# Splitting eighteen weight tiles of a hybrid attention / state-space layer earlier, in two slots of their own

## The chip, the cores and the metric

The kernel runs on one Trainium2 chip, on all 8 NeuronCores. Each core has its own program image and its own inputs; there is no communication between cores. The time is device microseconds (us) of the slowest core. The kernel before takes 986.35 us (median of 3 runs, 985.59 to 987.03). The engines are called PE (TensorE, matrix products), DVE (VectorE), ACT (ScalarE), POOL (GpSimd) and SP (SyncE, which here only starts transfers). SBUF is the on-chip memory, PSUM the banks that PE writes.

## The reference

One layer over a sequence of 2048 tokens with 1024 channels, all in float32. From the input, an input projection makes the columns of two branches, an attention branch over windows of two 64-token chunks, and a state-space (SSD) branch with a convolution and a scan; both are projected back, merged by gates, and projected out:

```python
h = standardize(x) * (1.0 + scale[:, None, :]) + shift[:, None, :]
q, k, v, g_attn, z, xbc, dt_raw, g_merge = split_columns(h @ w_in, IN_WIDTHS)
q = partial_rotary((q + bq).reshape(bsz, seq, ATTN_HEADS, HEAD_DIM), pos)
k = partial_rotary((k + bk).reshape(bsz, seq, ATTN_KV_HEADS, HEAD_DIM), pos)
y_attn = sliding_window_sink_attention(q, k, v, sinks) * jax.nn.silu(g_attn)
y_ssd = mamba2_ssd_branch(z, xbc, dt_raw, conv_w, conv_b, dt_bias, a_log, d_skip, norm_w)
g_a, g_s = jnp.split(jax.nn.sigmoid(g_merge + b_merge), N_BRANCHES, axis=-1)
mixed = g_a * (y_attn @ w_br_attn) + g_s * (y_ssd @ w_br_ssd)
out = mixed @ w_out
res = DEEPNORM_ALPHA * x + gate[:, None, :] * out
return standardize(res) * ln_g + ln_b
```

q has 8 column tiles of 128, g_attn ("gate") 8, k and v one each: 18 tiles of 1024 x 128 weights, which is what this change is about.

## The kernel before, in words

Every core owns 256 of the 2048 tokens, but the scan needs the whole past: each core projects x, B, C and dt for four blocks of 512 tokens that end with its own (0 to 3, `NB = 4`). A block has 20 weight tiles, called x tiles (`block_tiles`: 4 groups of 5; 24 in the last block). I number them 0 to 19 in block 0, 20 to 39 in block 1, 40 to 59 in block 2. The last block also does, group by group, the core's own scan output (`own_steps`). Behind the scan comes the attention part, the "tail": the tiles k, v, then for each of two key heads (kv = 0, 1) four q tiles and four gate tiles (`own_unit`), then rounds of attention with branch and merge tiles, then the last branch, the output projection and the last normalisation.

A float32 product is made of three products of split operands (`three`, L589 to L591): high part times high part, high times low, low times high. So every weight tile of 128 x 1024 must be split once loaded:

- SP starts the load of the raw tile into one of five slots (`load`, L500), when the unit five loads earlier has released the slot.
- ACT copies it to the rounded high part (`split` on ACT, L915), POOL subtracts to get the low part (`split` on POOL, L1843), in place of the raw one. Both do this three loads ahead (`next_split`, `AHEAD = 3`).
- PE waits for the low part (`split_slot`) and does 24 products for the unit.

The x tiles are needed in all four blocks. In block 0 they are split as above, and the two parts are stored to a buffer in HBM, `w_parts` (`store`, L509). In blocks 1 to 3 SP loads the two parts ready split (`load`, L497), two transfers of 512 KB each instead of one, and ACT and POOL have nothing to do for them (`ready_split`).

The order on every engine is the order of the program text; there is no scheduler. What a q tile does, in the tail: PE makes the projection; ACT (`rope_in`) first splits the next weight tile, then adds the bias (`rf`, L1145), then makes the high part (`rf_hi`, L1148); DVE makes the low part (`rf_lo`, L1654); PE multiplies both with a permutation (`partners`, L815 and L816), which stands behind the next tile's projection; DVE multiplies with the sines (`rb`, L1661), POOL with the cosines (`ra`, L1939), and DVE adds (`qbuf`, L1749). For k the last step is four additions on half the partitions each (`kz`, L1675). In the x tiles the chain is: PE projects; ACT applies the last tap of the convolution from PSUM (L1057) and the tanh of the tile before (L969); DVE the three other taps (L1414) and the gating of the tile before (L1443, both inputs in SBUF), and takes over what PE has transposed of the tile before that (`take`, L1479). PE transposes (L644) a tile once its gating is there and the previous transposed one has been taken.

## Time and profile before

| what | value |
|---|---|
| time, median of 3 runs | 986.35 us |
| time of the profiled execution | 987.66 us |
| its span on the slowest core (core 4) | 985.8 us |
| spans of the 8 cores | 974.3 to 985.8 us |
| PE busy | 890.8 us (90%) |
| DVE busy | 690.3 us (70%) |
| ACT busy | 388.4 us (39%) |
| POOL busy | 391.8 us (40%) |
| weight splits on ACT (L915) | 106, mean 1054 ns |
| weight splits on POOL (L1843) | 106, mean 2478 ns |
| transfers on SP's queue | 164.80 MB, 49.8% of 16 DMA engines |

The busy figures are sums over the whole span. POOL's busy share over time has a hole: the page's line for POOL, in 40 equal slices, is `2644965400012100022105642634625675685652`; from slice 9 to slice 19, blocks 1 and 2 of the scan, POOL is almost idle, because there the weights come ready split. PE's line is `0378999999999999999999899899899979989975`: full from slice 5 on, with dips in the last block and in the tail.

### The profile page before, as it was taken

How to read it: one execution, taken by the hardware profiler on the slowest of the kernel's cores; microseconds unless marked ns; L12 is line 12 of the kernel's file. 1: busy time of each engine (PE TensorE's matmuls, PEld its weight loads, DVE VectorE, ACT ScalarE, POOL GpSimd, SP SyncE). 2: the span in 40 equal slices, each digit the busy share in tenths (PEclk: the TensorE clock that was granted, in tenths of full speed). 3: DMA queues.
4: the chain of work that ended last, by engine and by line, in shares of the span. 5: the costliest groups of instructions: out<-in, count | busy, mean ns of one | idle time of the engine just before them, and what ended most of it. 6: DMA issues, size and time to landing. Idle time of an engine off the chain costs nothing. (4 is left out here: it accounts for less than half of the span.)

```text
span 985.8 us, 13458 instructions; the slowest of 8 cores (974.3 to 985.8 us)
## 1 busy us (share of the span) xinstructions
PE 890.8 (90%) x4888; PEld 748.7 (76%) x4888; DVE 690.3 (70%) x1164; ACT 388.4 (39%) x711; POOL 391.8 (40%) x211
## 2 busy tenths in 40 slices
PE   0378999999999999999999899899899979989975
PEld 0357787777787787778777797787787769979975
DVE  5867977676765686766667527858859766988854
ACT  2455744441332332233424244325235344645441
POOL 2644965400012100022105642634625675685652
PEclk9678999999999999999999999999999999999988
DMA  8699754693442563433444474463453344444541
GB/s 274 234 310 337 251 201 179 230 310 144 171 168 95 203 224 136 163 134 128 150 154 136 124 242 129 136 214 122 140 209 107 108 150 124 134 137 128 167 135 54
DMA packets 53009, 169.88 MB, mean 172 GB/s; under 512 B 5040, under 2 KB 14544, under 8 KB 51408
## 3 DMA queue, kind: packets, MB, share of 16 engines
q1 hardware_dynamic: 44576, 164.80, 49.8%
q10 hardware_dynamic: 8368, 4.23, 1.6%
q8 instruction: 39, 0.64, 0.3%
q14 instruction: 26, 0.21, 0.1%
HBM read 146.96 MB, written 22.05 MB: 171 GB/s over the span
## 5 line engine op out<-in xcount | busy, mean ns | idle before, releaser
L1843 POOL TENSOR_TENSOR w_lo<-w_raw,w_hi 128x1024 fp32r<-128x1024 f32 x106 | 261.7, 2478 | 277.1 <-ACT w_hi L915 276.7
L589 PE MATMUL ubank<-h_hi,w_hi 128*128 128x512 f32 (+3 forms) x944 | 348.9, 370 | 0.0
L591 PE MATMUL ubank<-h_hi,w_lo 128*128 128x512 f32 (+3 forms) x944 | 338.4, 358 | 0.0
L590 PE MATMUL ubank<-h_lo,w_hi 128*128 128x512 f32 (+3 forms) x944 | 337.8, 358 | 0.0
L590 PEld LDWEIGHTS ubank<-h_lo,w_hi 128*128 128x128 f32 x944 | 180.6, 191 | 25.8 <-issue 2.6
L589 PEld LDWEIGHTS ubank<-h_hi,w_hi 128*128 128x128 f32 x944 | 180.4, 191 | 26.0 <-issue 2.6
L591 PEld LDWEIGHTS ubank<-h_hi,w_lo 128*128 128x128 f32 x944 | 180.0, 191 | 26.1
L1414 DVE SCALAR_TENSOR_TENSOR conv<-ubank,prm,conv 128x509 f32<-128x509 f32 (+2 forms) x192 | 143.7, 749 | 26.2 <-ACT hist L1062 19.7
L1057 ACT ACTIVATE conv<-ubank,prm 128x512 f32<-128x512 f32 x64 | 49.8, 777 | 253.5 <-PE ubank L591 253.5
L915 ACT ACTIVATE w_hi<-w_raw 128x1024 fp32r<-128x1024 f32 x106 | 110.9, 1054 | 47.5 <-PE ubank L591 35.0
L1852 POOL TENSOR_TENSOR h_lo<-hf,h_hi 128x512 fp32r<-128x512 f32 x28 | 37.7, 1348 | 187.9 <-DVE h_hi L1269 187.9
L1409 DVE TENSOR_TENSOR conv<-conv,edge 128x3 f32<-128x3 f32 x48 | 7.8, 162 | 102.5 <-ACT conv L1057 75.9
L1443 DVE SCALAR_TENSOR_TENSOR conv<-th,conv 128x512 f32<-128x512 f32 x64 | 73.8, 1154 | 0.0
L589 PE MATMUL ubank<-ys_hi,w_hi 128*128 128x256 f32 x192 | 58.2, 303 | 0.0
L591 PE MATMUL ubank<-ys_hi,w_lo 128*128 128x256 f32 x192 | 54.3, 283 | 0.0
L590 PE MATMUL ubank<-ys_lo,w_hi 128*128 128x256 f32 x192 | 54.3, 283 | 0.0
L644 PE MATMUL bank_x<-ident,conv 128*128 128x128 f32 x256 | 39.6, 278 | 14.0 <-DVE xd L1486 12.9
L658 PE MATMUL bank_o<-xw,btok 128*128 128x512 f32 x112 | 50.7, 593 | 0.0
L644 PEld LDWEIGHTS bank_x<-ident,conv 128*128 128x128 f32 x256 | 31.2, 142 | 25.6 <-issue 17.4
L1414 DVE SCALAR_TENSOR_TENSOR bc<-ubank,prm,bc 128x509 f32<-128x509 f32 (+3 forms) x60 | 41.8, 696 | 11.3 <-ACT hist L1062 6.7
L1914 POOL TENSOR_TENSOR state<-state,decb 128x512 f32<-128x512 f32 x12 | 14.3, 1195 | 74.3 <-DVE decb L1396 74.3
L1479 DVE TENSOR_TENSOR xw<-bank_x,tokw 128x512 f32<-128x512 f32 (+1 forms) x64 | 39.4, 616 | 4.2 <-PE bank_x L644 4.2
(233 smaller groups left out, 1369.8 us busy)
## 6 DMA issues: line engine op xcount, KB each, us to landing
w_raw<-w_tiles SPq DMA_DIRECT2D x106, 512.0 KB, 3.6
w_hi<-w_parts SPq DMA_DIRECT2D x60, 512.0 KB, 3.3
w_lo<-w_parts SPq DMA_DIRECT2D x60, 512.0 KB, 4.4
ada_w<-w_ada SPq DMA_DIRECT2D x12, 1024.0 KB, 17.4
w_parts<-w_hi SPq DMA_DIRECT2D x20, 512.0 KB, 2.7
w_parts<-w_lo SPq DMA_DIRECT2D x20, 512.0 KB, 4.4
xn<-x SPq DMA_DIRECT2D x4, 2048.0 KB, 14.4
csb<-cs_dram ACTq DMA_DIRECT2D x8, 512.0 KB, 5.5
```

The source lines that it names most:

```text
L589: pe.matmul(out_ap, a_hi, m_hi, start=first, stop=False)
L590: pe.matmul(out_ap, a_hi, m_lo, start=False, stop=False)
L591: return pe.matmul(out_ap, a_lo, m_hi, start=False, stop=last)
L644: mm = pe.transpose(bank_x[:, P * c:P * c + P], src[:, P * c:P * c + P], ident[:, :])
L658: mm = pe.matmul(bank_o[:, :], btok[:, pair, c, :], xw[:, c, :], start=(c == 0), stop=(c == n - 1))
L915: act.activation(w_hi[:, l % SLOTS, 0:n], w_raw[:, l % SLOTS, 0:n], ACT.Copy).then_inc(*hi_ready.done())
L1057: act.activation(conv_slot(key)[:, lo:T], bank[:, lo:T], ACT.Identity, scale=par("conv_w", 4 * ct + 3), bias=par("conv_b", ct)).then_inc(* ...
L1414: ins = dve.scalar_tensor_tensor(out[:, at:T], bank[:, at + w - 3:T + w - 3], par("conv_w", 4 * ct + w), out[:, at:T], ALU.mult, ALU.add)
L1443: dve.scalar_tensor_tensor(out_ap, th[:, n % 2, cols], 1.0, src, ALU.add, ALU.mult).then_inc(*gated.done())
L1479: ins = dve.tensor_tensor(view(xw[:, 0:n, ch]), src[:, 0:n], wide(tokw[:, b % 2, 0:n, pair], n), ALU.mult)
L1843: pool.tensor_tensor(w_lo[:, l % SLOTS, 0:n], w_raw[:, l % SLOTS, 0:n], w_hi[:, l % SLOTS, 0:n].bitcast(F32), ALU.subtract).then_inc(*lo_r ...
L1852: pool.tensor_tensor(h_lo[b % 2][:, k, :], hf[:, k % 2, :], h_hi[b % 2][:, k, :].bitcast(F32), ALU.subtract).then_inc(*hlo_ready.done())
```

## The change

The 18 tiles k, v, q and gate are split while blocks 1 and 2 of the scan run. For them there are two slots of their own, `pre_raw` and `pre_lo` (the same place, where `ys_hi` and `ys_lo` lie later) and `pre_hi` (new space). One tile is handled for every second x tile: SP loads tile i at x tile 22 + 2i, ACT copies the high part at x tile 19 + 2i, POOL subtracts the low part there, and SP stores both parts to `w_parts` at x tile 25 + 2i (SP's own program runs about five loads ahead of PE). Later, in the tail, these 18 tiles are loaded like the x tiles of blocks 1 to 3: two transfers each, no split on ACT or POOL, and PE waits for the transfers.

```diff
+PRE = [("k",), ("v",)] + [(kind, kv, j) for kv in range(KV) for kind in ("q", "gate") for j in range(4)]
+PRE_AT = {18 + 2 * i: i for i in range(len(PRE))}
+PRE_SLOTS = 2
 def ready_split(l):
     key = LOADS[l]
-    return key[0] == "x" and key[1] > 0 and key[2:] in KEPT
+    return key in PRE or key[0] == "x" and key[1] > 0 and key[2:] in KEPT
...
+        pre_raw = place("pre_raw", [P, PRE_SLOTS, KT * P], at=o_a + 16 * K)
+        pre_lo = place("pre_lo", [P, PRE_SLOTS, KT * P], F32R, at=o_a + 16 * K)
+        pre_hi = place("pre_hi", [P, PRE_SLOTS, KT * P], F32R)
...
+                    if LOADS[l] in PRE:
+                        i = PRE.index(LOADS[l])
+                        sp.wait_ge(*pre_stored[i % PRE_SLOTS].at(2 * (i // PRE_SLOTS) + 2))
...
+            def pre_load(i):
+                s = i % PRE_SLOTS
+                if i >= PRE_SLOTS:
+                    sp.wait_ge(*pre_stored[s].at(2 * (i // PRE_SLOTS)))
+                sp.dma_start(pre_raw[:, s, :], w_tiles[WTILE[PRE[i]]]).then_inc(*pre_landed[s].done())
+            def pre_store(i):
+                s = i % PRE_SLOTS
+                sp.wait_ge(*prelo_ready.at(i + 1))
+                for part, of in enumerate((pre_hi, pre_lo)):
+                    sp.dma_start(w_parts[len(KEPT) + i, part], of[:, s, :].bitcast(F32)).then_inc(*pre_stored[s].done())
...
+                if key[0] == "x":
+                    if TILE[key] - 4 in PRE_AT:
+                        pre_load(PRE_AT[TILE[key] - 4])
+                    if TILE[key] - 7 in PRE_AT:
+                        pre_store(PRE_AT[TILE[key] - 7])
...
+            def pre_high(i):
+                s = i % PRE_SLOTS
+                act.wait_ge(*pre_landed[s].at(i // PRE_SLOTS + 1))
+                act.activation(pre_hi[:, s, :], pre_raw[:, s, :], ACT.Copy).then_inc(*prehi_ready.done())
...
+                else:
+                    for s in range(PRE_SLOTS):
+                        act.wait_ge(*pre_stored[s].at(len(PRE)))
...
                     next_split(key)
+                    if n - 1 in PRE_AT:
+                        pre_high(PRE_AT[n - 1])
...
+            def pre_low(i):
+                s = i % PRE_SLOTS
+                pool.wait_ge(*prehi_ready.at(i + 1))
+                pool.tensor_tensor(pre_lo[:, s, :], pre_raw[:, s, :], pre_hi[:, s, :].bitcast(F32), ALU.subtract
+                                   ).then_inc(*prelo_ready.done())
...
                     next_split(key)
+                    if TILE[key] - 1 in PRE_AT:
+                        pre_low(PRE_AT[TILE[key] - 1])
```

The added lines move the line numbers of the program: POOL's split L1843 becomes L1892, its rotation L1939 becomes L1996, SP's load L497 becomes L518.

SP's instructions where block 1 begins, before: each pair of L497 is one x tile, L475 loads the input of block 2.

```order
L509 DMA w_parts<-w_hi 128x1024
L509 DMA w_parts<-w_lo 128x1024
L497 DMA w_hi<-w_parts 128x1024
L497 DMA w_lo<-w_parts 128x1024
L475 DMA xn<-x 128x4x1024
L497 DMA w_hi<-w_parts 128x1024
L497 DMA w_lo<-w_parts 128x1024
```

And SP's instructions at the same place now, from the load of x tile 22 on.

```order
L528 DMA pre_raw<-w_tiles 128x1024
L492 DMA xn<-x 128x4x1024
L518 DMA w_hi<-w_parts 128x1024
L518 DMA w_lo<-w_parts 128x1024
L518 DMA w_hi<-w_parts 128x1024
L518 DMA w_lo<-w_parts 128x1024
L528 DMA pre_raw<-w_tiles 128x1024
L518 DMA w_hi<-w_parts 128x1024
L518 DMA w_lo<-w_parts 128x1024
L534 DMA w_parts<-pre_hi 128x1024
L534 DMA w_parts<-pre_lo 128x1024
```

For every two x tiles (four transfers) one load and two stores have been put in, 512 KB each.

POOL's instructions from the last splits of block 0 to the end of block 1, before.

```order
L1843 TENSOR_TENSOR w_lo<-w_raw,w_hi 128x1024 x2
L1914 TENSOR_TENSOR state<-state,decb 128x512 x2
L1852 TENSOR_TENSOR h_lo_50<-hf,h_hi_49 128x512 x4
L1914 TENSOR_TENSOR state<-state,decb 128x512
L1852 TENSOR_TENSOR h_lo_50<-hf,h_hi_49 128x512 x2
```

The same stretch of POOL now.

```order
L1892 TENSOR_TENSOR w_lo<-w_raw,w_hi 128x1024 x2
L1902 TENSOR_TENSOR pre_lo<-pre_raw,pre_hi 128x1024 x2
L1971 TENSOR_TENSOR state<-state,decb 128x512
L1902 TENSOR_TENSOR pre_lo<-pre_raw,pre_hi 128x1024 x3
L1971 TENSOR_TENSOR state<-state,decb 128x512
L1907 TENSOR_TENSOR h_lo_50<-hf,h_hi_49 128x512
L1902 TENSOR_TENSOR pre_lo<-pre_raw,pre_hi 128x1024
L1907 TENSOR_TENSOR h_lo_50<-hf,h_hi_49 128x512 x2
```

The subtractions of the 18 tiles stand between the decay of the state (L1914, now L1971) and the low parts of the next block's input (L1852, now L1907).

POOL's instructions in the tail, from the last step of the scan to the second key head, before.

```order
L1881 TENSOR_TENSOR ybuf<-ybuf,zbuf 128x512
L1843 TENSOR_TENSOR w_lo<-w_raw,w_hi 128x1024
L1939 TENSOR_TENSOR ra<-rf,trg 128x320
L1946 MEMSET vw_hi 128x1280
L1946 MEMSET vw_lo 128x1280
L1843 TENSOR_TENSOR w_lo<-w_raw,w_hi 128x1024 x2
L1939 TENSOR_TENSOR ra<-rf,trg 128x256
L1843 TENSOR_TENSOR w_lo<-w_raw,w_hi 128x1024
L1939 TENSOR_TENSOR ra<-rf,trg 128x256
```

The same stretch of POOL now.

```order
L1936 TENSOR_TENSOR ybuf<-ybuf,zbuf 128x512
L1996 TENSOR_TENSOR ra<-rf,trg 128x320
L2003 MEMSET vw_hi 128x1280
L2003 MEMSET vw_lo 128x1280
L1996 TENSOR_TENSOR ra<-rf,trg 128x256 x4
L1892 TENSOR_TENSOR w_lo<-w_raw,w_hi 128x1024 x8
L1996 TENSOR_TENSOR ra<-rf,trg 128x256 x4
```

All splits between the four rotations of a key head are gone; the eight that stand between the two heads are those of the branch and merge tiles.

## Rows read from the trace of the kernel before

**Rows 1.** What PE waited for from 785 to 930 us: in total, times, longest.

```profile
PE bank_s L815 <- DVE rf_lo L1654: 8.8, 4, 6.4
PE bank_o L589 <- DVE ptb_lo L1772: 3.8, 4, 1.5
PE bank_y L815 <- DVE rf_lo L1654: 2.2, 3, 0.7
PE bank_y L815 <- DVE ys_lo L1591: 0.7, 1, 0.7
PE ubank L719 <- DVE ybuf L1583: 0.2, 1, 0.2
```

**Rows 2.** PE in order of time, 804 to 821 us: start, duration, [idle before <- releaser].

```profile
804.54 0.28 PE L591 MATMUL ubank<-h_hi,w_lo 128*128 128x256 f32 x1
...
811.18 0.58 PE L815 MATMUL bank_s<-rf_hi,partner 128*128 128x256 f32 x1 [6.35 <-DVE rf_lo L1654]
...
811.77 0.41 PE L589 MATMUL ubank<-h_hi,w_hi 128*128 128x256 f32 x1
...
816.22 0.28 PE L815 MATMUL bank_y<-rf_hi,partner 128*128 128x256 f32 x1
...
820.28 0.39 PE L815 MATMUL bank_s<-rf_hi,partner 128*128 128x256 f32 x1 [0.78 <-DVE rf_lo L1654]
```

**Rows 3.** DVE in order of time, 796 to 812 us.

```profile
801.62 0.49 DVE L1661 TENSOR_TENSOR rb<-bank_y,trg 128x320 f32<-128x320 f32 x1 [0.77 <-issue]
802.22 8.45 DVE L1675 TENSOR_TENSOR kz<-ra,rb 64x320 f32<-64x320 f32 x4
810.70 0.42 DVE L1654 TENSOR_TENSOR rf_lo<-rf,rf_hi 128x256 fp32r<-128x256 f32 x1
```

**Rows 4.** POOL in order of time, 801 to 812 us.

```profile
801.89 4.96 POOL L1843 TENSOR_TENSOR w_lo<-w_raw,w_hi 128x1024 fp32r<-128x1024 f32 x2
806.80 0.97 POOL L1939 TENSOR_TENSOR ra<-rf,trg 128x256 f32<-128x256 f32 x1
807.74 2.58 POOL L1843 TENSOR_TENSOR w_lo<-w_raw,w_hi 128x1024 fp32r<-128x1024 f32 x1
```

**Rows 5.** ACT in order of time, 816 to 821 us.

```profile
816.42 1.06 ACT L915 ACTIVATE w_hi<-w_raw 128x1024 fp32r<-128x1024 f32 x1 [3.93 <-PE ubank L591]
817.38 0.46 ACT L1145 ACTIVATE rf<-ubank,prm 128x256 f32<-128x256 f32 x1
817.87 0.42 ACT L1148 ACTIVATE rf_hi<-rf 128x256 fp32r<-128x256 f32 x1
```

**Rows 6.** DVE in order of time, 816 to 821 us.

```profile
818.32 1.90 DVE L1654 TENSOR_TENSOR rf_lo<-rf,rf_hi 128x256 fp32r<-128x256 f32 x1 [0.71 <-ACT rf_hi L1148]
```

**Rows 7.** PE in order of time, 865 to 878 us.

```profile
865.84 0.39 PE L589 MATMUL bank_o<-ptb_hi,vw_hi 128*128 128x256 f32 x1 [0.89 <-DVE ptb_lo L1772]
...
873.59 0.39 PE L815 MATMUL bank_s<-rf_hi,partner 128*128 128x256 f32 x1 [1.02 <-DVE rf_lo L1654]
...
877.70 0.39 PE L815 MATMUL bank_y<-rf_hi,partner 128*128 128x256 f32 x1 [0.74 <-DVE rf_lo L1654]
```

**Rows 8.** DVE's gating L1443 from 196 to 477 us (blocks 1 and 2): min/median/max ns.

```profile
L1443 DVE SCALAR_TENSOR_TENSOR conv<-th,conv x32: 679/681/684, 199.4 to 465.1; 128x512 f32<-128x512 f32 x32
```

**Rows 9.** The same line from 100 to 190 us (block 0).

```profile
L1443 DVE SCALAR_TENSOR_TENSOR conv<-th,conv x11: 681/2147/2403, 98.9 to 183.5; 128x512 f32<-128x512 f32 x11
```

**Rows 10.** What PE waited for from 90 to 195 us (block 0).

```profile
PE bank_x L644 <- DVE xw L1479: 0.7, 2, 0.4
```

**Rows 11.** Busy time by stretch: us, PE, PEld, DVE, ACT, POOL, PEclk, DMA share, GB/s.

```profile
196.00:477.00 281.00, 281.00 (x1300) 221.59 (x1298) 191.70 (x369) 90.15 (x184) 30.20 (x26) 1.00 0.49 171
50.00:75.00 25.00, 19.04 (x72) 13.40 (x72) 15.70 (x22) 12.66 (x19) 10.64 (x6) 0.78 1.00 319
```

**Rows 12.** PE's transposes in order of time, 239 to 247 us (block 1).

```profile
239.90 0.60 PE L644 MATMUL bank_x<-ident,conv 128*128 128x128 f32 x4
...
245.82 0.60 PE L644 MATMUL bank_x<-ident,conv 128*128 128x128 f32 x4
```

More of the change, by code:

```diff
@@ L156, with kept @@
 KEPT = {key[2:]: n for n, key in enumerate(k for k in LOADS if k[0] == "x" and k[1] == 0)}
+PRE = [("k",), ("v",)] + [(kind, kv, j) for kv in range(KV) for kind in ("q", "gate") for j in range(4)]
+PRE_AT = {18 + 2 * i: i for i in range(len(PRE))}
+PRE_SLOTS = 2
 def ready_split(l):
     key = LOADS[l]
-    return key[0] == "x" and key[1] > 0 and key[2:] in KEPT
+    return key in PRE or key[0] == "x" and key[1] > 0 and key[2:] in KEPT
+def kept(l):
+    return len(KEPT) + PRE.index(LOADS[l]) if LOADS[l] in PRE else KEPT[LOADS[l][2:]]
 SPLITS = [l for l in range(NL) if not ready_split(l)]
@@ L347, in program @@
         cs_dram = nc.dram_tensor("cs_dram", [NH, OWN], F32, kind="Internal").ap()
-        w_parts = nc.dram_tensor("w_parts", [len(KEPT), 2, P, KT * P], F32, kind="Internal").ap()
+        w_parts = nc.dram_tensor("w_parts", [len(KEPT) + len(PRE), 2, P, KT * P], F32, kind="Internal").ap()
         def par(name, n=None, m=None):
@@ L407, in program @@
         w_landed = [Signal(f"w_landed{n}", 16) for n in range(SLOTS)]
+        prehi_ready, prelo_ready = Signal("prehi_ready"), Signal("prelo_ready")
+        pre_landed = [Signal(f"pre_landed{n}", 16) for n in range(PRE_SLOTS)]
+        pre_stored = [Signal(f"pre_stored{n}", 16) for n in range(PRE_SLOTS)]
         w_stored = [Signal(f"w_stored{n}", 16) for n in range(SLOTS)]
@@ L492, in load @@
                 if ready_split(l):
-                    first = LOAD[("x", 0) + LOADS[l][2:]]
-                    sp.wait_ge(*w_stored[first % SLOTS].at(stores_of_slot(first)))
+                    if LOADS[l] in PRE:
+                        i = PRE.index(LOADS[l])
+                        sp.wait_ge(*pre_stored[i % PRE_SLOTS].at(2 * (i // PRE_SLOTS) + 2))
+                    else:
+                        first = LOAD[("x", 0) + LOADS[l][2:]]
+                        sp.wait_ge(*w_stored[first % SLOTS].at(stores_of_slot(first)))
                     for part, to in enumerate((w_hi, w_lo)):
-                        sp.dma_start(to[:, l % SLOTS, :].bitcast(F32), w_parts[KEPT[LOADS[l][2:]], part]
+                        sp.dma_start(to[:, l % SLOTS, :].bitcast(F32), w_parts[kept(l), part]
                                      ).then_inc(*w_landed[l % SLOTS].done())
@@ L1033, in finish_hi @@
                     act.wait_ge(*unit_filled.at(UNIT[("br", g - 1, KT - 1)] + 1))
+                else:
+                    for s in range(PRE_SLOTS):
+                        act.wait_ge(*pre_stored[s].at(len(PRE)))
                 for t in range(4):
```

## The prediction, made before the changed kernel was run

> **What bounds the kernel now.** I first read the busy shares in 40 slices: PE is full over the scan, so there only PE's own work counts, and POOL is almost idle in blocks 1 and 2. The windows by stretch say it sharply: in 281 us of those two blocks PE is busy all the time, while DVE is busy 192 us and POOL 30 us [rows 11]. The change takes work out of the tail and puts it there, so the two questions are what PE waits for in the tail, and whether blocks 1 and 2 stay without a wait.
>
> Then I read PE's waits from the end of the scan to the last branch [rows 1]. Seven of them, 11.0 us together, are for `rf_lo`, the low part of a rotated q (or k) tile on DVE; one is 6.4 us long. Four (3.8 us) are for `ptb_lo`, one each for `ys_lo` and `ybuf` (0.9 us). All are for DVE. The reader is to see next why DVE is late. From 802.22 on, four `kz` additions on 64 x 320 elements take 8.45 us, although the product with the same 320 elements a moment before, which reads one operand from PSUM, takes 0.49 [rows 3]. In the same time POOL runs two splits, a rotation and a split, 4.96, 0.97 and 2.58 us, 8.51 in sum [rows 4]: each DVE addition lasts as long as one POOL instruction. The `rf_lo` right behind takes 0.42 [rows 3], another one, beside a split, 1.90 [rows 6]. So a DVE instruction with both inputs in SBUF stands still while POOL runs a subtraction, and one with an input in PSUM does not.
>
> The Trainium skill, "SBUF — State Buffer", section "Who interferes with whom", says that such a DVE instruction waits out a GpSimd instruction that reads SBUF, but not one that only writes it. By that rule the two memsets of `vw`, which stay, cost DVE nothing; no row here separates them, and the sum below is the same with or without it, but the rule speaks against this change too: the 18 subtractions moved will block DVE in blocks 1 and 2 in the same way, which is the second term below.
>
> **The gains, by start to start.** A PE product of 256 columns follows the one before by 0.12 us (from 816.22, 26 products of a tile and its permutation would end at 819.34). The next permutation really starts at 820.28: 4.06 us instead of 3.12 [rows 2]. A wait shown as 0.78 therefore costs 0.94, as the shown end of a product overlaps its successor by 0.16, and the first product after idle is 0.1 late again; I count each wait as itself plus 0.26.
>
> - The long wait. The q tile ahead of it ends with a start at 804.54, so the permutation could start at 804.66; it starts at 811.18 [rows 2]: 6.5 us.
> - The clock behind it. After that wait the products run at 0.21 us spacing, the 1.2 GHz level, until 815.2; the stretch from 811.18 to 816.22 takes 5.04 instead of 3.12 [rows 2]: 1.9 us. Without the idle time I expect the 2.4 GHz level throughout, as in the tiles before.
> - Six more waits for `rf_lo`: 11.0 - 6.35 = 4.65, plus 6 x 0.26 = 1.6: 6.2 us (checked with 873.59 to 877.70, 4.11 instead of 3.12 [rows 7]). The chain of one is: ACT's split 1.06 stands ahead of `rf` 0.46 and `rf_hi` 0.42 [rows 5], then `rf_lo` 1.90 behind POOL's split [rows 6]. PE needs it one projection (2.88) after the tile's end. Now: from 816.42 on, about 0.04 + 0.46 + 0.03 + 0.42 + 0.03 + 0.42 = 1.4 us. It has 1.5 us to spare, and what is late next is nothing: PE runs on its own.
> - `ys_lo` 0.7 and `ybuf` 0.2: POOL's three splits ahead of the last gating of the scan and ACT's two ahead of `rf` go. 0.9 + 0.5: 1.4 us.
> - `ptb_lo` at 865.84, 0.89 [rows 7]: POOL runs four splits on end there, three of them of q tiles, and two additions of DVE wait for them. With one left it is in time: 0.9 + 0.26 = 1.15 us. The three other waits for `ptb_lo` lie beside splits of branch and merge tiles, which stay: nothing.
>
> Sum: 6.5 + 1.9 + 6.2 + 1.4 + 1.15 = 17.15 us.
>
> **What the tail gets instead.** The k chain is the tight one. From the permutation of k on: `rb` is through after 1.1 us (801.62 + 0.49 against 800.99), but the rotation of the first q tile on POOL (0.97 [rows 4]) may hold the first `kz` until about 1.4; four `kz` at about 0.45 (the 0.49 of rows 3 less the overlap) end at 3.2, `rf_lo` at 3.65. PE wants it at 0.73 + 2.88 = 3.6. Between nothing and 1 us, I take 0.3. Each of the 18 units now needs two transfers, 1.05 MB, per 3.12 to 3.9 us, at most 336 GB/s for the four plain q tiles in a row. Where the queue was saturated on all cores it moved 319 GB/s [rows 11]: 3.3 us per tile, 0.2 more than PE takes. Slots are refilled five loads ahead, four units or 12 us, and such rows are 4 and 4 tiles, with scores (1 us) in the gate units: the debt stays below 2 us. Nothing, up to 1 us.
>
> **What blocks 1 and 2 pay.** Added for each of 18 tiles: ACT 1.05, POOL 2.4, one load and two stores. ACT (90 of 281 us busy) and POOL (30) have room [rows 11]. DVE: the copy on ACT stands right behind tanh, where block 0 has its split, so POOL's subtraction falls on the gating L1443 as there: 681 ns with POOL idle [rows 8], median 2147 with a split beside it [rows 9]. That is 1.5 us more on DVE for each, 18 x 1.5 = 26 us, onto 192 of 281. What counts is whether PE's transpose of the next tile finds the one before taken. Block 0 has a split beside every tile, twice as dense, plus further POOL sums, and there PE waited for it twice, 0.7 us in all [rows 10]; only bare tiles are at risk (5.92 us from transpose to transpose [rows 12], with no accumulation, transpose of the input or dt behind them). Of the 18 places six are bare: x tiles 19, 23, 25, 39, 43, 45. Ends: 0 and 6 x (0.44 + 0.26) = 4.2 us. I take 0.45 each, between the waits of block 0 and nothing: 2.7 us.
>
> Transfers: 281 us move 171 GB/s, 48 MB [rows 11]. 18 x 1.57 MB = 28.3 MB more make 76 MB, 272 GB/s; in a plain pair of tiles (2 x 5.92 = 11.84 us) 3.67 MB, 310 GB/s. That is under the 319 of the saturated stretch [rows 11], not by much. SP stands still at a store until POOL is done, and at the load after next until the stores have landed. Behind these waits are the x loads, issued four tiles (23 us) before PE needs them; the load for ACT is issued some 11 us before its copy. I cost it at nothing; if that cover went, ACT would wait in front of the next tap and PE four banks later.
> The Trainium skill, "HBM Reference", section "Specifications (TRN2)", gives each core of a pair about 358 GB/s. By that the 310 is no bound, by the measured 319 it is none either; no row here shows reads and writes mixed at that rate.
>
> **The sum** against the profiled execution: 987.66 - 17.15 + 0.3 + 2.7 = 973.5 us. The median of the runs shown is 1.3 lower (986.35), so 972.2 us. The waits are nearly the same on each core I looked at, so which core is slowest doesn't matter.
>
> **The rivals.**
>
> - A: blocks 1 and 2 pay more. In blocks 1 and 2 DVE has extra work that block 0 has less of (edge sums, statistics of the next input early in the block), and a delay of one tile meets the next. If every one of the 18 costs PE 0.5 us it is 9 instead of 2.7: 978.5. For it: DVE is at 68% and would be at 78%. Against: block 0, denser, shows 0.7 us.
> - B, the other side: the same mechanism with the delay not caught up in the tile between. A net loss starts where each subtraction costs PE 0.95 us (17.15 / 18); at the full 1.5 us of DVE's delay it is 27 us, 986.35 - 16.85 + 27 = 996.5. It needs PE to wait in tiles with an accumulation, which are longer, too. Unlikely.
> - C: transfers. Mixed reads and writes may run below 310 GB/s; then ACT's copy waits for its load or PE for its tile. At 280 GB/s a pair takes 13.1 us instead of 11.84, but the long tiles absorb most; or the tail's ready tiles are late by 0.6 us each for 8 to 10. About 5 us: 977.2.
> - D: the change doesn't do what it says for the long wait: `kz` still late, because POOL's rotations or memsets hold DVE as the splits did. Then 3 us of the 6.5 stay, and the clock's 1.9: 977.
>
> **How the numbers follow.** My forecast 0.67 (its own range 969.5 to 975.5), A 0.13, B 0.04, C 0.10, D 0.06. The range for 8 in 10 goes down to 969 (nothing paid in blocks 1 and 2, which gives 969.2) and up to 979, with A, C and D in it at the values above. Faster by over 0.2% (2 us, about what this measurement can tell from no change): 0.94; within: 0.02; slower: 0.04.
>
> **What would show it.** In PE's waits of the changed kernel no `rf_lo` over 0.5 us, and no stretch of the q tiles at the 1.2 GHz level; `kz` four in some 1.8 to 2.8 us; q tiles every 3.12 us; a `ptb_lo` wait fewer. In blocks 1 and 2: L1443 at about 2.1 us every other tile, a few PE waits at the transposes of 0.2 to 0.5 us, DMA share near 0.8. Wrong would be: PE waits for landed weights in the tail, ACT idle behind `pre_raw`, or PE waits of over 0.5 us at most of the 18 places.

## The result and the profile after

The changed kernel takes 973.87 us (median of 4 runs, 971.21 to 974.61), the kernel before 986.35 us in the same measurement: a ratio of 0.9869, with a 95% interval of 0.9843 to 0.9895, 1.3% faster. A second measurement of the same kernel gave 974.06 us and 0.9865 (0.985 to 0.988). All medians are of executions in the chip's faster state; those in its slower state, in which the cores of one die or both show a lower granted clock (1078.59 us once for the kernel before), are left out.

The profiled execution took 971.21 us. The page of the changed kernel (core 1, its slowest), busy time and share of each engine, and two of its lines over 40 equal slices:

```profile
PE 885.6 (91%) x4888; PEld 743.0 (77%) x4888; DVE 690.7 (71%) x1164; ACT 389.7 (40%) x711; POOL 392.8 (41%) x211
...
POOL 2644964511234222224112572551552632625652
...
DMA  9799755698985999985644365463463478584541
```

The work is the same, DVE and POOL are as busy as before. POOL's hole in slices 9 to 19 is partly filled. What has gone is waiting, and the waits of PE show where. Core 4 of the changed kernel, 785 to 930 us (in total, times, longest), against [rows 1]:

```profile
PE bank_o L628 <- DVE ptb_lo L1821: 4.4, 4, 1.6
PE ubank L628 <- DVE mix_lo L1841: 2.8, 2, 2.4
PE ubank L628 <- issue: 0.8, 1, 0.8
PE ubank L628 <- POOL w_lo L1892: 0.3, 1, 0.3
```

None of the seven waits for `rf_lo` (11.0 us) is left in the list, nor those for `ys_lo` and `ybuf`. The waits for `mix_lo` and `issue` aren't new: they stand at the output projection, which begins 18 us earlier now and so falls into this window (the `issue` of 0.8 us is at 941.5 us in the kernel before, at 923.5 here). The place of the long one, PE in order of time (start, duration), the first and the last product of a projection and the two permutations behind it and behind the next:

```profile
797.00 0.36 PE L628 MATMUL ubank<-h_hi,w_hi 128*128 128x256 f32 x1
...
799.83 0.28 PE L630 MATMUL ubank<-h_hi,w_lo 128*128 128x256 f32 x1
800.21 0.38 PE L854 MATMUL bank_s<-rf_hi,partner 128*128 128x256 f32 x1
...
803.41 0.28 PE L854 MATMUL bank_y<-rf_hi,partner 128*128 128x256 f32 x1
```

From the projection behind k's permutation to the first q permutation it is 3.21 us now, and the next is 3.20 later; in the kernel before PE stood still for 6.35 us at this place, and the next distance was 5.04 us at half clock [rows 2]. DVE and POOL on the same core say why. DVE in order of time:

```profile
797.50 2.19 DVE L1724 TENSOR_TENSOR kz<-ra,rb 64x320 f32<-64x320 f32 x4
799.73 0.43 DVE L1703 TENSOR_TENSOR rf_lo<-rf,rf_hi 128x256 fp32r<-128x256 f32 x1
```

and POOL:

```profile
797.11 0.74 POOL L1996 TENSOR_TENSOR ra<-rf,trg 128x256 f32<-128x256 f32 x1 [4.07 <-ACT rf L1194]
800.70 0.74 POOL L1996 TENSOR_TENSOR ra<-rf,trg 128x256 f32<-128x256 f32 x1 [2.85 <-ACT rf L1194]
```

The four `kz` take 2.19 us where they took 8.45 [rows 3], because POOL stands still between two rotations instead of running splits [rows 4].

**The span in four parts, on all cores.** The span of one core and one execution differs from the next by more than some terms of the prediction. So I cut it at three instructions that every core has: the accumulation (L658, now L697) at x tile 17, the one at x tile 57, and the first product of k's projection. The part between the first two is 40 tiles long, begins and ends three tiles ahead of blocks 1 and 2, and holds all 18 early subtractions; I call it by the two blocks. The starts are read from PE in order of time; some cores lack the record of the first and are left out there. In us:

| part | before | changed | changed, second profile |
|---|---|---|---|
| start to block 1 | 191.8 to 196.5 | 190.5 to 196.6 | 190.8 to 198.0 |
| blocks 1 and 2 | 281.4 on all cores | 282.8 to 283.7 | 282.8 to 284.1 |
| block 3 | 306.5 to 311.3 | 306.5 to 309.7 | 306.2 to 309.6 |
| k's projection to the end ("the tail") | 196.9 to 197.6, mean 197.1 | 180.2 to 181.6, mean 180.9 | 180.2 to 184.1, mean 183.0 |

The start and block 3 carry chance: block 3 takes 306.5, 308, 309.5 or 311 us in every kernel of this study (303.1 on one core of one profile), by core and execution, and the granted clock there is 0.99 or 0.98. The two other parts are steady, and in them the change is seen: 16.2 us gained in the tail (14.1 in the second profile), 1.8 us paid in blocks 1 and 2 (1.9). That is 14.4 and 12.2 us; the medians of the timed runs differ by 12.5 and 13.7.

**Blocks 1 and 2.** Windows of core 4 (PE, PEld, DVE, ACT, POOL, PE's clock, DMA share, GB/s), against [rows 11]:

```profile
196.00:477.00 281.00, 280.21 (x1294) 219.42 (x1292) 215.49 (x369) 108.45 (x202) 74.78 (x44) 1.00 0.85 273
```

DVE is busy 23.8 us longer (it was 191.7), though none of its instructions was added; 15.1 of these are on the gating, which took 21.8 us in 32 instructions and takes 36.9. The queues run at 0.85 with 273 GB/s. The prediction said 272 and near 0.8. PE waits for `xw` four times there, 0.8 us in all.

**What is new in the tail.** Before the tanh of the gate tile, ACT splits the first branch tile, whose load is not in yet. ACT of the changed kernel in order of time, with the idle time before an instruction and what ended it:

```profile
815.14 1.06 ACT L954 ACTIVATE w_hi<-w_raw 128x1024 fp32r<-128x1024 f32 x1 [4.90 <-DMA w_raw<-w_tiles]
```

On this core of the kernel before ACT waited for no load from 785 us on. And PE behind it, core 4 of the changed kernel:

```profile
824.06 0.36 PE L628 MATMUL ubank<-h_hi,w_hi 128*128 128x256 f32 x1 [0.28 <-POOL w_lo L1892]
...
828.25 0.39 PE L628 MATMUL bank_o<-ptb_hi,vw_hi 128*128 128x256 f32 x1 [1.08 <-DVE ptb_lo L1821]
```

The `ptb_lo` wait of 0.89 us [rows 7] is gone as forecast, and one of 1.08 stands at another place. The four waits for `ptb_lo` are longer together than before (4.4 against 3.8). On cores 0 and 2, where ACT's wait is shortest, there are three, 3.3 us in all.

### The profile page after: what moved, and what is told of

Read it like the earlier page. It is cut to its first block, busy times and chain, and to the rows that moved or that the text cites. A ratio compares the mean times of both kernels' runs of the same rounds, so it can differ in the third digit from the quotient of the medians.

```text
span 969.4 us, 13522 instructions; the slowest of 8 cores (962.9 to 969.4 us)
## 1 busy us (share of the span) xinstructions
PE 885.6 (91%) x4888; PEld 743.0 (77%) x4888; DVE 690.7 (71%) x1164; ACT 389.7 (40%) x711; POOL 392.8 (41%) x211
## 4 chain that ended last, share of the span: by engine, by line
PE 67%; DVE 18%; issue 7%; DMA 4%; ACT 2%; POOL 1%; SPq 1%; DVEq 0%; ACTq 0%
PE ubank L628 17%; PE ubank L630 17%; PE ubank L629 17%; PE bank_o L697 5%; PE bank_x L683 3%; DMA w_raw<-w_tiles 3%; DVE conv L1492 2%; DVE conv L1463 2%; DVE gmat L1566 1%; DVE dif L1555 1%; PE bank_y L598 1%; DMA xn<-x 1%; DVE th L1335 1%; DVE xn L1307 1%; PE bank_y L795 1%
## 5 line engine op out<-in xcount | busy, mean ns | idle before, releaser
L1892 POOL TENSOR_TENSOR w_lo<-w_raw,w_hi 128x1024 fp32r<-128x1024 f32 x88 | 217.9, 2484 | 270.6 <-ACT w_hi L954 270.2
L954 ACT ACTIVATE w_hi<-w_raw 128x1024 fp32r<-128x1024 f32 x88 | 92.1, 1054 | 28.8 <-DMA w_raw<-w_tiles 16.7
L1902 POOL TENSOR_TENSOR pre_lo<-pre_raw,pre_hi 128x1024 fp32r<-128x1024 f32 x18 | 43.6, 2421 | 142.1 <-ACT pre_hi L963 142.1
L1492 DVE SCALAR_TENSOR_TENSOR conv<-th,conv 128x512 f32<-128x512 f32 x64 | 89.7, 1402 | 0.0
L1907 POOL TENSOR_TENSOR h_lo<-hf,h_hi 128x512 fp32r<-128x512 f32 x28 | 37.7, 1347 | 75.2 <-DVE h_hi L1318 75.2
L1458 DVE TENSOR_TENSOR conv<-conv,edge 128x3 f32<-128x3 f32 x48 | 10.0, 208 | 80.0 <-ACT conv L1104 64.4
L697 PE MATMUL bank_o<-xw,btok 128*128 128x512 f32 x112 | 50.7, 592 | 0.0
```

Of the source, the lines that this page charges most:

```text
L697: mm = pe.matmul(bank_o[:, :], btok[:, pair, c, :], xw[:, c, :], start=(c == 0), stop=(c == n - 1))
L954: act.activation(w_hi[:, l % SLOTS, 0:n], w_raw[:, l % SLOTS, 0:n], ACT.Copy).then_inc(*hi_ready.done())
L1492: dve.scalar_tensor_tensor(out_ap, th[:, n % 2, cols], 1.0, src, ALU.add, ALU.mult).then_inc(*gated.done())
L1892: pool.tensor_tensor(w_lo[:, l % SLOTS, 0:n], w_raw[:, l % SLOTS, 0:n], w_hi[:, l % SLOTS, 0:n].bitcast(F32), ALU.subtract).then_inc(*lo_r ...
L1902: pool.tensor_tensor(pre_lo[:, s, :], pre_raw[:, s, :], pre_hi[:, s, :].bitcast(F32), ALU.subtract).then_inc(*prelo_ready.done())
```

## Experiments

The first four ran together, beside 15 runs of the kernel before (987.71 us); the next four together, beside 20 (987.78); the last three together, beside 11 (987.37). The parts of the span are the ones defined above.

### The changed kernel again

> The changed kernel itself, timed again beside the kernel before, because its four runs spread over 3.4 us (971.2 to 974.6) and the profiled pair differs by 16.5 us where the medians differ by 12.8. From the two traces: start to start, the stretch from k's projection to the scores of the second key head is 14.65 us shorter (100.14 to 85.49), blocks 1 and 2 are 1.0 us longer. So 13.6 us less: 973.0, if the clock falls equally often in both. If the profiled pair is typical, 16.5 us less: 970.

974.06 us, ratio 0.9865 (0.985 to 0.988): 13.7 us less than the kernel before, where the sum from the traces gave 13.6. The tail is 183.0 us in the mean of the cores, 2.1 longer than in the first profile. What ACT waits for in 785 to 930 us on core 4:

```profile
ACT w_hi L954 <- DMA w_raw<-w_tiles: 9.0, 2, 5.9
```

Over the cores the tail follows this wait. In the two profiles together: where ACT stands 3.1 to 3.4 us for the load, the tail is 180.2 to 180.6 us; at 4.2 to 4.9, 181.0 to 181.6; at 5.3 to 9.7, 182.9 to 184.1. So transfers do cost something in the tail, from nothing to 4 us by core and execution.

### The early splits alone

The 18 tiles are split and stored during blocks 1 and 2, but the tail loads and splits them raw as before; the stored parts are not used.

```diff
-    return key in PRE or key[0] == "x" and key[1] > 0 and key[2:] in KEPT
+    return key[0] == "x" and key[1] > 0 and key[2:] in KEPT
```

> The 18 tiles are loaded, split and stored in blocks 1 and 2 as in the changed kernel, but the tail loads and splits them again as the kernel before does (the stored parts are never read). It measures the price of blocks 1 and 2 by itself. My theory (DVE's gating is held by POOL in half the tiles and PE waits a little at bare ones): 1 us slower than before, PE waits at four or five transposes of 0.2 us each. Rival (the price is larger and the profile of one execution doesn't show it): 3 us or more slower. Rival (nothing): within 0.5 us.

988.28 us, ratio 1.0021 (0.9999 to 1.0043). The tail is back at 197.0 (196.8 to 197.3) and its waits are those of before; blocks 1 and 2 take 282.8 to 284.3. PE's waits of core 4 in the tail:

```profile
PE bank_s L854 <- DVE rf_lo L1703: 8.8, 4, 6.3
PE bank_o L628 <- DVE ptb_lo L1821: 3.9, 4, 1.6
PE bank_y L854 <- DVE rf_lo L1703: 2.2, 3, 0.7
```

So the price is paid in the scan and the gain is made in the tail, and each stands by itself. The price is 1.4 to 2.9 us by core.

### Only ten tiles

```diff
-PRE = [("k",), ("v",)] + [(kind, kv, j) for kv in range(KV) for kind in ("q", "gate") for j in range(4)]
+PRE = [("k",), ("v",)] + [(kind, kv, j) for kv in range(1) for kind in ("q", "gate") for j in range(4)]
```

> Only k, v and the q and gate tiles of the first key head are split early (10 tiles, x tiles 19 to 37); the eight of the second are split in the tail as before. By the start-to-start sum the second head's part is 4.2 us for its four waits for rf_lo and 1.15 for the wait for ptb_lo, whose splits also come back; less some 0.5 us in block 2. So about 5 us slower than the whole change, 8 us faster than before: 978. If the gain all hangs on the long wait for kz, it is as fast as the whole change.

977.47 us, ratio 0.989 (0.9875 to 0.9905). Blocks 1 and 2 take 282.1 to 282.5 us (one core 283.3), 0.7 to 1.1 more than before for 10 tiles; the tail 184.6 to 188.4, mean 186.2. On core 4 the waits for `rf_lo` are back for the second key head alone:

```profile
PE bank_s L854 <- DVE rf_lo L1703: 1.7, 2, 1.0
PE bank_y L854 <- DVE rf_lo L1703: 1.4, 2, 0.7
```

The first ten tiles give 10.9 of the 16.2 us of the tail; the long wait with its half clock is among them. The tail follows ACT's wait for a load here too: 184.6 us on core 4, where it is 3.0 us, and 188.4 on core 0, where it is 5.9. So the ten tiles alone are worth up to 12.5 us.

### Two loads moved out of the way

SP issues the loads of `lng` and `lnb`, the parameters of the last normalisation, which land as 512 KB each, between the weight loads of the first gate tiles, ahead of the branch tile for which ACT waits. Here they are issued where the last branch begins.

```diff
-                if key == ("gate", 0, 0):
+                if key == ("br", 5, 0):
```

> The changed kernel with the two transfers of the last normalisation's scale and shift (1 MB, lng and lnb) moved from the load of the first gate tile to the load of the last branch's first tile. In the changed kernel ACT stands 4.9 us in front of the first branch tile's split for its landing, ahead of the gate's tanh, and PE then waits 0.3 us for a low part and 1.1 us for ptb_lo, both new. My theory (the queue is full, and these 1 MB, about 3.2 us, are in it just then): ACT's wait falls to some 1.7 us, the two new waits of PE go, 1.5 to 2 us faster than the changed kernel. Rival (the wait is that of the ready-split tiles alone, or the wait for ptb_lo is a matter of the new rhythm and not of the landing): no change.

971.6 us, ratio 0.9837 (0.9824 to 0.985), the fastest of the kernels so far; run again it was 971.93 us, 0.984 (0.9827 to 0.9852). ACT of core 4 in order of time, the same split:

```profile
815.52 1.06 ACT L954 ACTIVATE w_hi<-w_raw 128x1024 fp32r<-128x1024 f32 x1 [2.74 <-PE ubank L630]
```

It waits for PE's projection, as it should, and not for the load. PE's waits for `ptb_lo` in 785 to 930 us, same core:

```profile
PE bank_o L628 <- DVE ptb_lo L1821: 3.1, 3, 1.6
```

The tail is 180.0 to 180.4 us on all eight cores, and 180.0 to 180.4 in the second profile: 17.0 us below that of before, with no spread left. This is the whole gain of the tail; the changed kernel gives 0.8 to 2.9 us of it back, by how late a load lands.

### Both idle splits put back

After the change, at each place in the tail where a split stood, ACT makes an idle copy of 128 x 1024 elements and POOL then an idle subtraction of the same size, in the early slots. The weights still come ready split, so only the load of the two engines returns.

```diff
+                    if LOADS[l] in PRE:
...
+                        act.wait_ge(*unit_filled.at(UNIT[(key if key[0] != "br" else ("br", key[1], 2 * key[2] + 1))] + 1))
...
+                        act.activation(pre_hi[:, 0, :], pre_hi[:, 0, :].bitcast(F32), ACT.Copy).then_inc(*act_dummy.done())
...
+                    if LOADS[l] in PRE:
...
+                        pool.wait_ge(*act_dummy.at(dummies[0] + 1))
...
+                        pool.tensor_tensor(pre_hi[:, 1, :], pre_hi[:, 1, :].bitcast(F32), pre_hi[:, 1, :].bitcast(F32), ALU.subtract).then_inc(*pool_dummy.done())
```

> The changed kernel, with idle work put where the splits of the 18 tiles stood in the tail: ACT copies a 128 x 1024 tile onto itself, and POOL, once ACT is through, subtracts one from itself in place. The transfers are those of the changed kernel. Theory (what was removed is the engines' work, and POOL's holds DVE): all of the gain is gone again, about 15 us slower than the changed kernel, kz additions at about 2.4 us each, the long wait of PE back at some 6 us and the 1.2 GHz stretch behind it. Rival (the gain came from elsewhere, as PE waiting for landed parts instead of POOL's low parts): as fast as the changed kernel.

987.08 us, ratio 0.9997 (0.9981 to 1.0014). The tail is 193.9 to 194.8 us. PE's waits of core 4:

```profile
PE bank_s L855 <- DVE rf_lo L1715: 5.2, 4, 3.7
PE bank_o L629 <- DVE ptb_lo L1833: 3.5, 4, 1.6
PE ubank L759 <- DVE ybuf L1644: 2.2, 1, 2.2
PE bank_y L855 <- DVE rf_lo L1715: 1.4, 3, 0.6
```

DVE of the same core in order of time:

```profile
801.99 4.26 DVE L1736 TENSOR_TENSOR kz<-ra,rb 64x320 f32<-64x320 f32 x4
```

The gain is gone while the transfers stay as the change has them. So the gain comes from the time that the splits take on ACT and POOL, and not from the raw loads. The waits aren't copies of the old ones, though: the longest for `rf_lo` is 3.7 us and not the 6 I expected, as `kz` takes 4.26 us and not 8.45, and 2.2 us stand at `ybuf`, where the kernel before shows 0.2. The idle subtractions are shorter than the splits (1.89 us for one against 2.39) and meet other instructions.

### A fill in place of the subtraction

The same, but POOL makes three fills of the tile, which only write. The lines against the kernel with both idle splits:

```diff
-                        pool.tensor_tensor(pre_hi[:, 1, :], pre_hi[:, 1, :].bitcast(F32), pre_hi[:, 1, :].bitcast(F32), ALU.subtract).then_inc(*pool_dummy.done())
...
+                        for n in range(3):
+                            pool.wait_ge(*pool_dummy.at(3 * dummies[0] + n))
+                            pool.memset(pre_hi[:, 1, :].bitcast(F32), 0.0).then_inc(*pool_dummy.done())
```

> As the kernel with both, but POOL, instead of one subtraction, writes the 128 x 1024 tile with a memset three times, which is as long or longer (about 0.95 us each by the 1.16 us for 1280 columns) and reads nothing from SBUF. Theory (DVE instructions with two SBUF inputs are held only by a POOL instruction that reads): no DVE instruction is lengthened, but POOL's rotation ra comes late by the memsets in front of it, and with it qbuf and kz; 0 to 6 us slower than the changed kernel, with kz at about 0.5 us each. Rival (any POOL instruction on SBUF holds DVE): as slow as the kernel with both.

983.81 us, ratio 0.9959 (0.9937 to 0.998): 9 to 10 us above the changed kernel, where I had expected 0 to 6, and some 3 to 4 below the kernel with both idle splits. The tail is 193.2 to 193.3 us on six cores, 191.0 and 191.2 on two. Yet DVE is not held. DVE of core 4 in order of time:

```profile
809.70 1.99 DVE L1736 TENSOR_TENSOR kz<-ra,rb 64x320 f32<-64x320 f32 x4
```

and POOL in the same stretch:

```profile
808.00 6.08 POOL L1919 MEMSET pre_hi<- 128x1024 f32 x6
814.04 0.74 POOL L2020 TENSOR_TENSOR ra<-rf,trg 128x256 f32<-128x256 f32 x1
```

All four `kz` run at 0.5 us each in the middle of the fills. The cost has another way in: POOL itself is late, since three fills (3.0 us) are longer than the subtraction (2.4), and its next piece of work stands behind them. PE's waits of core 4:

```profile
PE bank_o L629 <- DVE ptb_lo L1833: 4.6, 4, 2.5
PE ubank L759 <- DVE ybuf L1644: 3.3, 1, 3.3
PE bank_y L855 <- DVE rf_lo L1715: 1.4, 3, 0.9
PE bank_s L855 <- DVE rf_lo L1715: 0.5, 2, 0.2
```

The gating of the last scan step is late by 3.3 us, and the half clock stands behind that wait now. This run separates two ways in which POOL costs: holding DVE (which only a subtraction does), and being late itself (which both do). The long wait for `rf_lo` needs the first: it is 3.7 us beside subtractions, and here none for `rf_lo` is over 0.9. The run does not price the first alone in the tail, as three fills also make POOL later than one subtraction does.

### Only ACT's idle copy

ACT's idle copy as above, and nothing on POOL.

```diff
+                    if LOADS[l] in PRE:
...
+                        act.activation(pre_hi[:, 0, :], pre_hi[:, 0, :].bitcast(F32), ACT.Copy).then_inc(*act_dummy.done())
```

> Only ACT's idle copy, nothing on POOL. A q tile's chain then is 0.04 + 1.0 + 0.46 + 0.42 + 0.42, with the steps between about 2.45 us, under the 2.88 us of a projection: no wait of PE comes back in the q tiles. Within 0.5 us of the changed kernel. Rival (ACT's split in front of rf is what made rf_lo late): the waits of 0.7 to 1.0 us come back, 5 to 6 us slower.

973.73 us, ratio 0.9873 (0.9852 to 0.9894), the same as the changed kernel. The tail has two groups of cores, 180.7 to 181.5 and 183.7 to 184.1, as in the second profile of the changed kernel. PE's waits of core 4 have these two in addition to those of the changed kernel:

```profile
PE bank_s L855 <- DVE rf_lo L1715: 0.5, 1, 0.5
PE bank_y L855 <- DVE ys_lo L1652: 0.4, 1, 0.4
```

ACT's copy ahead of `rf` costs PE less than 1 us of the tail. The gain is POOL's.

### Only POOL's idle subtraction

Without ACT's copy, POOL's idle subtraction is released by the end of the unit.

```diff
+                    if LOADS[l] in PRE:
...
+                        pool.wait_ge(*unit_filled.at(UNIT[(key if key[0] != "br" else ("br", key[1], 2 * key[2] + 1))] + 1))
...
+                        pool.tensor_tensor(pre_hi[:, 1, :], pre_hi[:, 1, :].bitcast(F32), pre_hi[:, 1, :].bitcast(F32), ALU.subtract).then_inc(*pool_dummy.done())
```

> Only POOL's idle subtraction, started by the end of the unit (so 1 us earlier than behind ACT's copy). In a q tile it holds DVE from the unit's end to 2.4 us behind it; rf_lo, ready at 1.0, then ends at about 2.85, just when PE wants it: no wait or about 0.1 us each. For k, the first kz is held to 2.4 and the rotation 0.7 stands behind it, kz then 4 x 0.5, rf_lo at about 5.6 instead of 3.2: one wait of PE of about 2.5 us. So 2 to 5 us slower than the changed kernel, and the two together (the kernel with both) more than the sum of each alone.

985.11 us, ratio 0.998 (0.9958 to 1.0002), about 11 us above the changed kernel and not 2 to 5 as I expected. The tail is 191.7 to 193.6 on seven cores, 187.5 on one. DVE of core 4 in order of time:

```profile
797.73 4.94 DVE L1725 TENSOR_TENSOR kz<-ra,rb 64x320 f32<-64x320 f32 x4
```

POOL in the same stretch:

```profile
796.83 1.89 POOL L1907 TENSOR_TENSOR pre_hi<-pre_hi 128x1024 fp32r<-128x1024 f32 x1 [5.04 <-PE ubank L631]
798.68 0.99 POOL L2008 TENSOR_TENSOR ra<-rf,trg 128x256 f32<-128x256 f32 x1
800.44 1.89 POOL L1907 TENSOR_TENSOR pre_hi<-pre_hi 128x1024 fp32r<-128x1024 f32 x1 [0.77 <-PE ubank L631]
```

And what PE waited for on that core, 785 to 930 us:

```profile
PE ubank L759 <- DVE ybuf L1633: 3.9, 1, 3.9
...
PE bank_s L855 <- DVE rf_lo L1704: 2.8, 1, 2.8
```

`kz` takes 4.94 us beside two subtractions and a rotation, 2.19 in the changed kernel and 1.99 beside fills. What I had left out is the clock. Core 5, the slowest of this execution, has the same two waits; the two windows in which its granted clock is at the 1.2 GHz level (0.50), one over the end of each wait:

```profile
798.20:805.00 6.80, 4.97 (x24) 4.98 (x25) 5.28 (x7) 1.63 (x4) 3.51 (x3) 0.50 0.82 279
811.90:818.70 6.80, 6.00 (x28) 6.00 (x29) 3.09 (x7) 0.47 (x2) 0.91 (x2) 0.50 0.37 149
```

PE works 4.97 and 6.00 us in them at half the clock, which loses half of it, 5.5 us; where PE stands idle the clock costs nothing. The tail of this core is 193.6 us, 13.5 above the 180.1 that it takes where nothing else disturbs it: waits of 3.9 and 2.8, 0.4 more for `ptb_lo`, some 0.26 for the start behind each of three more waits (0.8), and the 5.5 of the clock make 13.4. Two windows of 10 us of the changed kernel, core 4:

```profile
795.00:805.00 10.00, 9.91 (x83) 9.70 (x82) 7.34 (x16) 2.68 (x6) 2.23 (x3) 1.00 0.95 269
805.00:815.00 10.00, 10.00 (x87) 10.00 (x86) 3.27 (x8) 2.56 (x4) 0.74 (x1) 1.00 1.00 356
```

Here the clock stays at 1.00. So the two long waits of this run, 6.7 us as shown, cost about twice that with the clock behind them. One warning on this run: its stand-in waits for the unit's end, so POOL does it just ahead of the last gating, and the 3.9 us for `ybuf` belong to the experiment rather than to the kernel before, which shows 0.2 there [rows 1].

### Blocks 1 and 2 without a subtraction

On the base of the kernel with the two loads moved (run again here as the first of the three), POOL fills the early low parts with zeros where it subtracted. So the low parts of these 18 tiles are left out.

> The same kernel as lng_late, as the base of the two that run beside it: about 971 to 973 us, 180.1 us from the k projection to the end on every core, 283.1 us for blocks 1 and 2 on the median core.

971.93 us; tail 180.0 to 180.4; blocks 1 and 2 282.9 to 283.9.

```diff
-                pool.tensor_tensor(pre_lo[:, s, :], pre_raw[:, s, :], pre_hi[:, s, :].bitcast(F32), ALU.subtract
-                                   ).then_inc(*prelo_ready.done())
+                pool.memset(pre_lo[:, s, :].bitcast(F32), 0.0).then_inc(*prelo_ready.done())
```

> lng_late, with POOL's subtraction of the low part of the 18 tiles in blocks 1 and 2 replaced by a fill with zeros of the same tile, which reads nothing and takes 0.97 instead of 2.4 us; so the low parts of k, v, q and gate are zero. Loads, ACT's copies and stores stay. Blocks 1 and 2 take 281.4 us on every core in the kernel before and 283.1 in lng_late. Theory 1, the 1.7 us come from DVE's gating, which stands still beside a subtraction that reads SBUF: here they go, 281.4 to 281.7 us, the gating is back at 0.68 us, the waits for xw are gone, and the time is 1.5 to 2 us below lng_late. Rival, they come from the transfers (0.85 instead of 0.49 of the queues) or from ACT's copy ahead of the next tap: 283 us still. The tail is the same in both, 180.1.

Blocks 1 and 2 take 281.38 or 281.39 us on six cores, to 0.02 us what the kernel before has, with all loads, copies and stores in place. Windows of core 4:

```profile
196.00:477.00 281.00, 281.00 (x1300) 221.45 (x1299) 193.94 (x371) 107.45 (x202) 47.40 (x44) 1.00 0.85 269
```

DVE is nearly back, at 193.9 us against 191.7, with the queues still at 0.85. So on these cores the 1.4 to 2.5 us of blocks 1 and 2 are DVE's, held by the subtractions, and none of it is the transfers'.

But the other two cores of the same execution, 6 and 7, took 288.4 and 287.6 us. The time shows no gain that is clear of noise: 972.05 us, against 971.93 for its base, and a ratio of 0.9827 (0.9813 to 0.9842) against 0.984, with overlapping intervals; I had expected 1.5 to 2 us less. The price is shown by the cut at fixed instructions and not by the time. The profiled run with the two late cores took 976.73 us, the runs beside it 970.3 to 973.7. ACT's wait of core 6 in blocks 1 and 2:

```profile
ACT pre_hi L963 <- DMA pre_raw<-w_tiles: 40.6, 9, 9.6
```

It is 7.1 us in 5 times on core 4 of the changed kernel and at most that on its other cores; in its second profile it is 15.5 us on core 4, whose stretch is no longer for it (282.8 us). Behind the 40.6 us of core 6 PE waited 4.7 us for `xw`, 3.3 at once:

```profile
PE bank_x L683 <- DVE xw L1528: 4.7, 2, 3.3
```

That is ACT standing in front of the next tap, the way in which the prediction said a late load would reach PE. It hit two cores with neighbouring numbers.

### Two branch tiles more

The first two branch tiles are split early as well, 20 tiles in all.

```diff
-PRE = [("k",), ("v",)] + [(kind, kv, j) for kv in range(KV) for kind in ("q", "gate") for j in range(4)]
+PRE = [("k",), ("v",)] + [(kind, kv, j) for kv in range(KV) for kind in ("q", "gate") for j in range(4)] + [("br", 3, 0), ("br", 3, 1)]
```

> lng_late, with the first two branch tiles of the tail added to the 18, at x tiles 55 and 57: 20 tiles ready split. Two splits of ACT and POOL go from among the gate tiles, where PE waits 0.8 and 1.1 us for ptb_lo behind ACT's split. Theory: one or two of these waits go, the tail shrinks from 180.1 by 1 to 2 us, blocks 1 and 2 grow by 0.2: 970.5 to 971.5 us. Rival: the tail then needs 2 more transfers where it already has the most, a landed tile comes late, and the tail is as long as or longer than before this edit: 972 to 974.

974.37 us, ratio 0.9867 (0.9842 to 0.9892). The tail is 178.2 to 180.9 us, mean 179.6, only 0.6 less, for one `ptb_lo` wait fewer on core 4:

```profile
PE bank_o L628 <- DVE ptb_lo L1821: 2.5, 2, 1.6
```

The six runs fall in two groups: 970.62, 971.59 and 971.66, and 977.08, 977.61 and 978.33. The profiled execution is the 978.33. Six of its cores are ordinary, but cores 2 and 3 took 290.3 and 290.5 us for blocks 1 and 2, and ACT's wait on core 3 in 196 to 500 us is

```profile
ACT pre_hi L963 <- DMA pre_raw<-w_tiles: 47.8, 13, 7.9
```

Again two neighbours, again the early loads, 7 us more than on the other cores. Kernels with early splits have more such executions among the timed ones: 998.11 us for the early splits alone, with cores 0 and 1 the longest (992 and 996 us), 993.9 for the same kernel, with the same two, and 991.7 with both idle splits put back, with cores 2 and 3 at 989.9 each. None of the 49 runs of the kernel before that went into its medians took over 991.06 us. These timed executions have no profile, so it is not shown that early loads are the cause there too. The time being that of the slowest core, a good tail doesn't help such an execution.

## Why the prediction came out as it did

The time was forecast at 972.2 us in 969 to 979, and is 973.87. By its steps:

- **The long wait, 6.5, and the clock behind it, 1.9: as forecast.** The distance between the permutations is 3.20 us, and the granted clock is 1.00 from 795 to 815 us.
- **Six more waits for `rf_lo`, 6.2: as forecast.** None is left, and the whole tail, in the kernel where nothing else disturbs it, is 17.0 us shorter. The terms of the prediction, all of them in the tail, make 17.15 - 0.3 = 16.85. The shown waits alone, 11.0 for `rf_lo`, 0.9 for `ys_lo` and `ybuf` and 0.9 for `ptb_lo`, and 1.9 of clock would have made 14.7, so counting 0.26 us more for each wait was right.
- **The cause of the waits: as forecast for the long one.** `kz` takes 8.45 us beside splits, 4.94 and 4.26 beside idle subtractions, 2.19 beside a rotation and 1.99 beside fills, and with fills there is no long wait for `rf_lo`. That the gain is POOL's time and not ACT's or the transfers' is shown: POOL's idle work alone takes about 11 us back (with a wait at `ybuf` that the kernel before doesn't have), ACT's alone nothing. How much of it is DVE held and how much POOL itself late is not: beside fills, which do not hold DVE, the tail is 12.6 us longer than the undisturbed 180.1. The Trainium skill, "SBUF — State Buffer", section "Who interferes with whom", states that DVE with both inputs in SBUF waits for a GpSimd instruction that reads SBUF and not for one that only writes it; the trace agrees, by the 1.99 us beside six fills of 6.08 us.
- **What stays of the k chain, 0.3: as forecast.** The last product of the projection starts at 799.83, so the permutation could start at 799.95; it starts at 800.21, just after `rf_lo` ends (799.73 + 0.43). That is 0.26 us, and 0.1 more at the product behind it.
- **"Transfers ... Nothing, up to 1 us" in the tail: the step that failed.** It cost 0.8 us in the profiled execution and 2.9 in the second, the difference to the 180.1 us that the tail takes with the two loads moved. I had compared rates for the weight tiles alone, 336 GB/s asked for and 319 measured, and looked at the landing of ready tiles at PE. The sum left out `lng` and `lnb`, 1.05 MB in the same stretch, about 3 us at the 356 GB/s that the full queue moved at 805 to 815 us; with them moved away nothing of the cost is left. (The Trainium skill, "HBM Reference", section "Specifications (TRN2)", gives about 358 GB/s for a core of a pair; this stretch agrees with it, at 356.) What was late was a raw tile, which ACT needs before its tanh, three loads earlier than PE does; I looked at PE's deadline, and the earlier one was ACT's.
- **`ptb_lo`, 1.15: mis-sized.** The wait of 0.89 went, and a new 1.08 and 0.28 came behind ACT's wait. With the loads moved the new ones go: 3 waits and 3.1 us instead of 4 and 3.8. That is 0.7 + 0.26, close to the term, but on core 4 of the changed kernel it gave nothing.
- **Blocks 1 and 2, 2.7: right mechanism, too large.** It is 1.4 to 2.3 us by core in the changed kernel, 1.8 in the mean. The gating is held, but less: L1492 has a median of 682 ns there and a maximum of 2393, where I had expected 2.1 us at every other tile. DVE's busy time grew by 23.8 us, of which 15.1 are on this line, where I had 26 on it alone; POOL's subtraction also falls on other instructions of DVE. PE waits in four or five places, 0.8 to 1.5 us in all (0.6 to 1.7 in the second profile), most of them 0.2, under half of the 0.45 for each of six. The fills show that on six cores there is no other part.
- **Transfers in blocks 1 and 2, "I cost it at nothing":** right for the time of the changed kernel, wrong as a statement on the margin. With the same transfers, and with two tiles more, a pair of cores lost 6 to 7 us in one profiled execution each. Rival C (5 us, one chance in ten) describes it, in place and nearly in price; it showed on no core in the two profiles of the changed kernel or the two of the one with the loads moved.
- **Rivals A, B and D** are excluded: A asked for 9 us in blocks 1 and 2; B for PE waits of 0.95 us at all 18 tiles; D for a late `kz`.

What stays open: which execution falls to late early loads, and why it takes neighbouring cores. There is one profile each of two kernels in which it happened, and nine profiles of kernels with 18 early tiles in which it did not; whether fewer bytes cure it was not tried. The `ptb_lo` waits that remain, 3.1 us, were not pursued beyond the two extra branch tiles.

## What to carry to other kernels

Where an engine's work is moved to a stretch in which it idles, look at whom it holds there: here 18 subtractions on an idle POOL made DVE 24 us busier and PE paid 2 of them. When transfers are made denser, list the deadline of each consumer in the queue, not of the bottleneck alone: the one that hurt was a raw tile for ACT, and moving two loads of 512 KB behind it gave 2 to 3 us. And cut the span at fixed instructions on every core before comparing two profiles: the tail of the kernel before differs by 0.7 us over its cores where the span differs by 11.

## What the runs showed of the hardware that I had not expected

- A wait on PE is not the only price of a late engine. With waits of 3.9 and 2.8 us the granted clock fell to the 1.2 GHz level for 6.8 us each time, reaching 5.0 and 6.0 us beyond the wait, and 5.5 us more were lost.
- Four additions of DVE run at their own speed beside six fills of POOL (1.99 us) and not beside subtractions (8.45, 4.94 and 4.26). The fills still cost the kernel 9 to 10 us, because POOL was late.
- POOL's subtraction with one tensor as both inputs takes 1.89 us, with two tensors 2.39 to 2.58 (2.39 at 796.23 us of the kernel before, 2.58 in [rows 4]); so the idle subtraction stood in for the real one at four fifths of its size.
- A core's queue moved 356 GB/s in a stretch with a DMA share of 1.00, where the saturated start of the kernel before moved 319 [rows 11].
- Two cores with neighbouring numbers can both lose 6 to 7 us beside late loads in an execution in which the other six are on time to 0.02 us.
